# FFN 2 of a two-block fp32 kernel: six of eight weight pairs by seven products, the squares moved to ScalarE

## The chip, the cores and the metric

The kernel runs on one core of a Trainium2 chip. The metric is the device time of one execution in microseconds (us). Before the change it is 2571.99 us, the median of three runs (2571.6 to 2572.69).

## The reference

Two transformer-like blocks run one after the other on 256 tokens of width 2048, all in fp32. The change touches the last step of the second block, a feed-forward layer of width 8192, here called FFN 2, and, through shared helpers, the order of the products in the feed-forward layer of the first block (FFN 1):

```
h2 = rms_norm(x, g_ff)
x = x + jnp.square(jax.nn.relu(h2 @ w_ff1)) @ w_ff2
```

The row scale of the norm (`x_inv`) is applied behind the product, so the kernel computes relu(s * y) squared, with y = (x * g_ff) @ w_ff1 and s the scale of a token.

## The kernel before

**Precision.** fp32 is multiplied as three products of fp32r values. Each weight granule (two chunks of 128 rows by 512 columns, "granule") is split by ScalarE into a high part (`hi`, line 846) and by VectorE into a low part (`lo`, line 1504: raw minus high). TensorE then does high x high, low x high and high x low. A matmul streams 512 columns against 128x128 stationary values (a chunk of the tokens' side). The split parts lie in rings `w_hi` and `w_lo` of four granules. ScalarE may overwrite a granule's slot when TensorE has counted it as used (`gran_used`), so neither engine can be more than four granules ahead of TensorE.

**Seven products.** The first matrix of a feed-forward layer is taken for two blocks of 512 columns at once. Its 16 chunks of rows are eight units (0 to 7) of two granules. A unit gives a 2x2 block product (two token halves, two chunks, two column blocks). Done in the ordinary way (`ordinary`) it takes 8 block products, that is 24 matmuls. By a Strassen-Winograd form (`seven`) it takes 7, that is 21 matmuls, but needs sums of the weight blocks. VectorE forms T1 and T3 in one instruction (line 2026), T2 (2030) and T4 (2032) in `sums_seven`; ScalarE splits off their high parts (`hi_sums`, line 1190, two halves) and VectorE their low parts (`lo_sums`, line 2048, two halves); and three weight blocks are split in one instruction each (`hi_seven`, line 1181; `lo_blocks`, line 2039). The matching sums of the tokens' side (S1 to S4, "forms") are made once for the layer (`s_forms`, `first_forms`).

**A turn.** FFN 2 has seven turns, `block2`. Turn 0 does units 1, 3, 5, 7 by seven products (tuple `SEVEN`), turns 1 to 6 do units 0, 1, 3, 5, 7 (`FIVE`). A turn is: eight units into the accumulators in PSUM; `recombine` on VectorE (lines 2062 to 2073), whose first sum frees one pair of banks and whose last gives the two halves `gates` and `hid`; the activation; and four panels (2 to 5) of the second matrix, 16 matmuls by 3 each, with the activations of the turn before as the stationary side (`low_hi`, `low_lo`). Each panel is then added to the residual by VectorE (`add_x`, line 1942).

**The activation.** ScalarE does relu with the scale (`relu_rows`, line 1440) and VectorE multiplies once more by the scaled value (lines 2428 and 2435); VectorE flips 32x32 blocks (`flip`, line 2008), GpSimd moves them by 16 DMAs (`move`, line 767), ScalarE and VectorE split the moved rows (`hid_turn`, lines 1155 and 2001), which also frees the buffer for the next move.

**Order.** Every engine runs its own list, written out by hand and in order. Across engines only counting semaphores are waited for. VectorE's list in a steady turn, from the end of the turn before: lo(5,0), lo(5,1), sums_seven(0), lo(5,2), lo(5,3), lo_sums(0), add_x(4), sums_seven(1) with lo_blocks(0) between its first and second sum, add_x(5), lo_sums(1) first half, lo_blocks(1), lo_sums(1) second half; then the turn: units 2 and 3, hid_turn, units 4 and 5, units 6 and 7, hid_turn, lo(2,0), lo(2,1), recombine, lo(2,2), lo(2,3), multiply, flip, lo(3,0), multiply, and so on. lo(p,k) is granule k of panel p; an even unit is two lo, an odd one is sums_seven, lo_blocks, lo_sums. ScalarE's list has the same order, one step ahead: behind recombine it is relu, hi(3,0), relu, hi(3,1) to hi(3,3).

Of the kernel before, what the change touches and what calls it, by code (L numbers as in the profile page):

```python
# [38 lines left out]
P = 128  # L39
TOK = 2  # L40
# [45 lines left out]
FIVE = (0, 1, 3, 5, 7)  # L86
# [93 lines left out]
def two_blocks(nc, x, positions, attn_norm_g, w_in, b_gate, q_a_norm_g, w_q_b, kv_a_norm_g, w_kv_b,  # L180
# [50 lines left out]
    first_pair = place("first_pair", [P, 2, S], F32, act_at + 4 * 2048)  # L231
    first_sum = place("first_sum", [P, 4, P], F32, act_at + 4 * 2560)
    first_hi = place("first_hi", [P, 4, P], F32R, arena_at + 4 * 1536)
    first_lo = place("first_lo", [P, 4, P], F32R, k_rope_at)
# [243 lines left out]
    def order(five):  # L478
        return FIVE if five else SEVEN

    def sevens(i, u, five=False):

        if five:
            return i * len(FIVE) + (FIVE.index(u) - TURNS1 - 1)
        return i * len(SEVEN) + SEVEN.index(u)

    def buffer_of(u, five):

        b = order(five).index(u) % 2
        return t_sum[b], t_his[b if five else 0], t_lo[b]  # L490
# [8 lines left out]
    with block:  # L499
# [336 lines left out]
        def _(act):  # L836
# [347 lines left out]
            def hi_sums(u, i, five=False, halves=range(2)):  # L1184

                t, t_high, _ = buffer_of(u, five)
                act.wait_ge(t_used, sevens(i, u, five) + (1 if five and u else 2))
                for h in halves:
                    act.wait_ge(t_sum_ready, sevens(i, u, five) * 2 + (h + 1))
                    nc.scalar.activation(t_high[:, 2 * h:2 * h + 2], t[:, 2 * h:2 * h + 2], ACT.Copy  # L1190
                                         ).then_inc(t_hi_ready, 1)
# [19 lines left out]
            def block_sigmoids(at, i):  # L1211
# [6 lines left out]
                for t in range(TOK):  # L1218
                    nc.scalar.activation(act_f[:, t, :], gates[:, 1 - t, :], ACT.Sigmoid, scale=x_inv[:, t:t + 1])
# [211 lines left out]
            hi(at, 1, 6, 8)  # L1431
            hi_ordinary(first, 0, None)
            hi_sums(1, TURNS1)
# [3 lines left out]
            def relu_rows(dst, src, b):  # L1437
# [5 lines left out]
            def block2(at, i, last=False, five=True):  # L1443
# [3 lines left out]
                for u in (2, 4, 6):  # L1447
                    hi_ordinary(at, u, None)
                    hi_seven(at, u + 1, None)
                    hi_sums(u + 1, n, five)  # L1450
                    if u == 2:
                        hid_turn(b, 0, T_FF2 - 1)
                    if u == 6:
                        hid_turn(b + 1, 4, T_FF2 - 1)
                hi(at, 2, 0, 2)
                act.wait_ge(products, n * 3 + 1)
                nc.scalar.activation(first_product, aux[:, 0, :], ACT.Copy).then_inc(product_copied, 1)
                hi(at, 2, 2, 4)
# [5 lines left out]
                hi(at, 3, 1, 4)  # L1464
                hi(at, 4, 0, 4)
                if not five:
                    act.wait_ge(s_sums_ready, 3)
                    nc.scalar.activation(first_hi[:], first_sum[:], ACT.Copy).then_inc(s_hi_ready, 1)
# [7 lines left out]
                else:  # L1476
                    nxt = At("ffn2", i + 1)
                    hi_sums(0, n + 1, True)
                    hi_seven(nxt, 0, None)
                    hi_sums(1, n + 1, True, (0,))  # L1480
                    hi_seven(nxt, 1, None)
                    hi_sums(1, n + 1, True, (1,))

            block2(At("ffn2", 0), 0, five=False)
# [9 lines left out]
        def _(dve):  # L1494
# [522 lines left out]
            def sums_seven(at, u, i, halves=True, five=False, between=lambda: None):  # L2017
# [3 lines left out]
                t = buffer_of(u, five)[0]  # L2021
                dve.wait_ge(raw_loaded[r], at.loads(p, k))
                if halves:
                    dve.wait_ge(up_loaded[r], up_loads(i, u))
                dve.wait_ge(t_used, sevens(i, u, five) + (2 if five and u == 0 else 1))
# [3 lines left out]
                between()  # L2029
# [992 lines left out]
```

## Time and profile before

| what | value |
|---|---|
| median of 3 runs | 2571.99 us |
| the profiled execution's own time | 2571.57 us |
| its span | 2569.9 us |
| TensorE busy | 2564.9 us, 100% of the span |
| TensorE weight loads busy | 2134.8 us, 83% |
| VectorE busy | 2014.7 us, 78% |
| ScalarE busy | 1450.5 us, 56% |
| GpSimd busy | 538.1 us, 21% |
| DMA | 197 GB/s read from HBM over the span |

Busy time of TensorE includes overlap of pipelined matmuls, so the distance from one matmul's start to the next says more than their durations. The span runs from the first to the last instruction; the execution's own time is 1.67 us more.

### The profile page before, as it was taken

The numbers are of one execution on the slowest core, as the hardware profiler recorded it, in microseconds if no ns is written. First come the engines' busy times: TensorE is split into PE (matmuls) and PEld (weight loads), VectorE is DVE, ScalarE is ACT, GpSimd is POOL, SyncE is SP. The second block draws the span as 40 slices with busy tenths as digits, with TensorE's granted clock in tenths as the row PEclk, the third lists the DMA queues.
The fourth block names the chain that finished last, engine by engine and source line by source line (L and its number), as shares of the span: only waits on it lengthen the run. The fifth ranks groups of instructions, "written<-read, shape, count | busy, mean of one in ns | idle before, by whom it ended". The sixth has DMA issues, their size and how long they took to land.

```text
span 2569.9 us, 34187 instructions
## 1 busy us (share of the span) xinstructions
PE 2564.9 (100%) x11501; PEld 2134.8 (83%) x11501; DVE 2014.7 (78%) x2102; ACT 1450.5 (56%) x1615; POOL 538.1 (21%) x1034
## 2 busy tenths in 40 slices
PE   9999999999999999999999999999999999999999
PEld 8888888888888888888888888888888888888888
DVE  6767888666988888888887655566679988998895
ACT  5546666445565555555554557774455555555553
POOL 2212221233111212222124120003322112211121
PEclk9999999999999999999999999999999999999999
DMA  8666766766688888888787655556666766666664
GB/s 274 210 206 212 216 194 211 251 215 209 214 238 240 247 243 240 246 246 242 236 280 238 210 183 195 174 190 213 222 202 215 229 207 222 200 222 207 216 218 155
DMA packets 291153, 564.76 MB, mean 220 GB/s; under 512 B 28512, under 2 KB 41872, under 8 KB 290544
## 3 DMA queue, kind: packets, MB, share of 16 engines
q1 hardware_dynamic: 247616, 502.25, 59.0%
q0 software_dynamic: 43264, 61.18, 10.6%
q8 instruction: 57, 0.93, 0.2%
q14 instruction: 40, 0.33, 0.0%
q10 hardware_dynamic: 176, 0.07, 0.0%
HBM read 503.75 MB, written 2.10 MB: 197 GB/s over the span
## 4 chain that ended last, share of the span: by engine, by line
PE 100%; DMA 0%; DVE 0%; ACTq 0%; issue 0%
PE pair L2496 23%; PE pair L2501 23%; PE pair L2505 23%; PE pair L2786 8%; PE aux L2786 6%; PE aux L2771 3%; PE aux L2768 3%; PE aux L2765 3%; PE pair L2765 1%; PE pair L2771 1%; PE pair L2768 1%; PE aux L2663 0%; PE aux L2658 0%; PE pair L2576 0%; PE pair L2583 0%; PE pair L2580 0%
## 5 line engine op out<-in xcount | busy, mean ns | idle before, releaser
L846 ACT ACTIVATE w_hi<-raw 128x1024 fp32r<-128x1024 f32 (+1 forms) x786 | 817.9, 1053 | 703.6 <-PE pair L2505 559.7
L1504 DVE TENSOR_TENSOR w_lo<-raw,w_hi 128x1024 fp32r<-128x1024 f32 (+1 forms) x788 | 937.1, 1214 | 333.6 <-ACT w_hi L846 314.9
L2496 PE MATMUL pair<-w_hi,lhs_hi 128*128 128x512 f32 x1568 | 422.5, 391 | 0.0
L2505 PE MATMUL pair<-w_lo,lhs_hi 128*128 128x512 f32 x1568 | 419.7, 389 | 0.0
L2501 PE MATMUL pair<-w_hi,lhs_lo 128*128 128x512 f32 x1568 | 419.4, 389 | 0.0
L767 POOL DMA_DIRECT2D arena<-arena x528 | 263.3, 604 | 664.6 <-DVE arena L2008 305.3
L2505 PEld LDWEIGHTS pair<-w_lo,lhs_hi 128*128 128x128 f32 x1568 | 294.0, 188 | 62.2 <-DVE w_lo L1504 1.0
L2501 PEld LDWEIGHTS pair<-w_hi,lhs_lo 128*128 128x128 f32 x1568 | 294.3, 188 | 61.7
L2496 PEld LDWEIGHTS pair<-w_hi,lhs_hi 128*128 128x128 f32 x1568 | 292.1, 188 | 59.7 <-issue 0.5
L2496 PE MATMUL pair<-w_hi,low_hi 128*128 128x512 f32 (+1 forms) x992 | 263.4, 387 | 0.0
L2501 PE MATMUL pair<-w_hi,low_lo 128*128 128x512 f32 (+1 forms) x992 | 262.0, 386 | 0.0
L2505 PE MATMUL pair<-w_lo,low_hi 128*128 128x512 f32 (+1 forms) x992 | 261.7, 385 | 0.0
L2501 PEld LDWEIGHTS pair<-w_hi,low_lo 128*128 128x128 f32 x992 | 185.7, 188 | 36.3
L2505 PEld LDWEIGHTS pair<-w_lo,low_hi 128*128 128x128 f32 x992 | 185.5, 188 | 36.3
L2496 PEld LDWEIGHTS pair<-w_hi,low_hi 128*128 128x128 f32 x992 | 185.5, 188 | 36.1
L1181 ACT ACTIVATE w_hi<-raw 128x1536 fp32r<-128x1536 f32 x74 | 110.3, 1490 | 160.3 <-PE aux L2786 93.9
L778 POOL DMA_DIRECT2D arena<-arena x256 | 125.5, 498 | 252.8 <-DVE arena L1550 182.7
L2048 DVE TENSOR_TENSOR t_lo<-t_sum,t_hi 128x1024 fp32r<-128x1024 f32 x148 | 174.7, 1218 | 1.4 <-issue 1.1
L1190 ACT ACTIVATE t_hi<-t_sum 128x1024 fp32r<-128x1024 f32 x148 | 150.5, 1051 | 26.0 <-PE aux L2786 18.2
L2039 DVE TENSOR_TENSOR w_lo<-raw,w_hi 128x1536 fp32r<-128x1536 f32 x74 | 130.1, 1758 | 33.0 <-ACT w_hi L1181 18.4
L787 POOL DMA_DIRECT2D xres<-sums x36 | 46.8, 1314 | 437.5 <-ACT sums L1200 398.7
L2768 PE MATMUL aux<-w_hi,lhs_lo 128*128 128x512 f32 x372 | 124.6, 389 | 0.0
(366 smaller groups left out, 3243.9 us busy)
## 6 DMA issues: line engine op xcount, KB each, us to landing
raw<-in_w_ff SPq DMA_DIRECT2D x128, 1024.0 KB, 5.2
raw<-in_w_in SPq DMA_DIRECT2D x118, 1024.0 KB, 5.5
raw<-in_w_ffn_down SPq DMA_DIRECT2D x44, 1024.0 KB, 5.1
raw<-in_w_ffn_gate SPq DMA_DIRECT2D x80, 512.0 KB, 6.7
raw<-in_w_ffn_up SPq DMA_DIRECT2D x80, 512.0 KB, 7.7
raw<-in_w_out SPq DMA_DIRECT2D x32, 1024.0 KB, 5.7
arena<-arena POOLq DMA_DIRECT2D x840, 32.0 KB, 4.4
xres<-sums POOLq DMA_DIRECT2D x36, 512.0 KB, 9.5
```

Of the source, the lines that this page charges most:

```text
L767: pool.dma_start(dst[f * 32:(f + 1) * 32, a], src[a * 32:(a + 1) * 32, f]).then_inc(moved, 16)
L778: pool.dma_start(turn_t[n % 2][f * 32:(f + 1) * 32, a], turn_x[n % 2][a * 32:(a + 1) * 32, f]).then_inc(row_moved[n % 2], 16)
L846: nc.scalar.activation(w_hi[:, at.slot(p, k), :, 0:width], raw[:, at.raw_slot(p, k), 2 * h:2 * h + 2, 0:width], ACT.Copy).then_inc(hi_read ...
L1190: nc.scalar.activation(t_high[:, 2 * h:2 * h + 2], t[:, 2 * h:2 * h + 2], ACT.Copy).then_inc(t_hi_ready, 1)
L1504: v.tensor_tensor(w_lo[:, at.slot(p, k), :, 0:n], raw[:, at.raw_slot(p, k), 2 * h:2 * h + 2, 0:n], w_hi[:, at.slot(p, k), :, 0:n].bitcast( ...
L2039: v.tensor_tensor(two_slots(w_lo, at, p, k)[:, 1:4], raw[:, at.raw_slot(p, k), 1:4], two_slots(w_hi, at, p, k)[:, 1:4].bitcast(F32), ALU.s ...
L2048: v.tensor_tensor(t_low[:, 2 * h:2 * h + 2], t[:, 2 * h:2 * h + 2], t_high[:, 2 * h:2 * h + 2].bitcast(F32), ALU.subtract).then_inc(t_lo_r ...
L2496: nc.tensor.matmul(ps[:, t, 0:n], hi_t[:, ch, tok], w_hi[:, s, c, 0:n], start=(begin or start and k == 0) and c == 0, stop=False)
L2501: nc.tensor.matmul(ps[:, t, 0:n], lo_t[:, ch, tok], w_hi[:, s, c, 0:n], start=False, stop=False)
L2505: mm = nc.tensor.matmul(ps[:, t, 0:n], hi_t[:, ch, tok], w_lo[:, s, c, 0:n], start=False, stop=stop and 2 * k + c == (end or kch) - 1)
L2768: nc.tensor.matmul(bank[t, w], lhs_lo[:, ch, tok], w_hi[:, s, w, :], start=False, stop=False)
L2786: mm = nc.tensor.matmul(bank, s, t, start=fresh and first and a, stop=last and z)
```

## The change

- In FFN 2, turn 0 does units 1, 3, 5, 6, 7 by seven products (the new `FIVE`), turns 1 to 6 do 0, 1, 3, 5, 6, 7 (`SIX`). Unit 6 is no longer ordinary. Forms for units 0 and 1 are made apart (`pair_forms`), that for unit 1 at the end of the stage before turn 0.
- In `seven` (FFN 1 too) the product with B21 comes third and gives both granules back after 9 matmuls, not 12; T1 and T3 come next and wait only for the first half of the low sums; the product with T2, now `second()`, comes behind them (in a turn's last unit, before them).
- ScalarE does relu and then the square of it in place (`relu_squares`); VectorE's four multiplications in a turn go away.
- VectorE's order: hid_turn comes between the two lo of unit 4; only lo(2,0) comes before recombine; lo(2,1), the second hid_turn and lo(2,2) come between recombine's first sum and the others, lo(2,3) behind them; lo_blocks(0) comes behind all of sums_seven(1); add_x(5) comes behind the first half of lo_sums(1).
- TensorE waits for the first hid_turn before panel 2's first two granules and for the second before the others.

```diff
-FIVE = (0, 1, 3, 5, 7)
+FIVE = (1, 3, 5, 6, 7)
+SIX = (0, 1, 3, 5, 6, 7)
...
-    first_hi = place("first_hi", [P, 4, P], F32R, arena_at + 4 * 1536)
-    first_lo = place("first_lo", [P, 4, P], F32R, k_rope_at)
+    one_hi = place("one_hi", [P, 4, P], F32R, arena_at + 4 * 1536)
+    one_lo = place("one_lo", [P, 4, P], F32R, k_rope_at)
...
+    zero_hi = place("zero_hi", [P, 4, P], F32R, arena_at + 4 * 2048)
+    zero_lo = place("zero_lo", [P, 4, P], F32R, arena_at + 4 * 2560)
...
+            def relu_squares(rows):
                 for t in range(TOK):
-                    nc.scalar.activation(dst[:, t, :], src[t], ACT.Relu, scale=x_inv[:, t:t + 1])
+                    nc.scalar.activation(rows[:, t, :], rows[:, t, :], ACT.Relu, scale=x_inv[:, t:t + 1])
+                act.drain()
+                nc.scalar.activation(rows, rows, ACT.Square)
                 act.drain().then_inc(act_ready, 1)
...
                 act.wait_ge(gates_ready, n + 1)
-                relu_rows(act_f, [gates[:, 1, :], gates[:, 0, :]], b + 2)
+                relu_squares(gates)
                 hi(at, 3, 0, 1)
-                act.wait_ge(hid_ready, b + 4)
-                relu_rows(gates, [hid[:, 0, :], hid[:, 1, :]], b + 3)
+                relu_squares(hid)
                 hi(at, 3, 1, 4)
...
@@ VectorE, recombine and block2 @@
                 v.tensor_tensor(hid, q0[:], first_product.unsqueeze(1).broadcast_to([P, 2, N]), ALU.add)
                 dve.drain().then_inc(evac_done, 1)
+                between()
                 dve.wait_ge(products, i * 3 + 3)
...
-                unit_pair(at, 2, n, False, five)
+                lo_ordinary(at, 2)
+                sums_seven(at, 3, n, units)
+                lo_blocks(at, 3)
+                lo_sums(3, n, units)
+                p, k = unit(4)
+                lo(at, p, k, k + 1)
                 hid_turn(b)
-                unit_pair(at, 4, n, False, five)
-                unit_pair(at, 6, n, False, five)
-                hid_turn(b + 1, 4)
-                lo(at, 2, 0, 2)
-                recombine(at, n, 0, five)
-                lo(at, 2, 2, 4)
+                sums_seven(at, 5, n, units)
+                lo(at, p, k + 1, k + 2)
+                lo_blocks(at, 5)
+                lo_sums(5, n, units)
+                for u in (6, 7):
+                    sums_seven(at, u, n, units)
+                    lo_blocks(at, u)
+                    lo_sums(u, n, units)
+                lo(at, 2, 0, 1)
+                def second_half():
+                    lo(at, 2, 1, 2)
+                    hid_turn(b + 1, 4)
+                    lo(at, 2, 2, 3)
+                recombine(at, n, 0, units, second_half)
+                lo(at, 2, 3, 4)
                 dve.wait_ge(act_ready, b + 3)
-                for t in range(TOK):
-                    v.scalar_tensor_tensor(act_f[:, t, :], gates[:, 1 - t, :], x_inv[:, t:t + 1],
-                                           act_f[:, t, :], ALU.mult, ALU.mult)
-                dve.drain().then_inc(hid_ready, 1)
-                flip(b + (2 + T_FF2), by_chunk(act_f), n_split=1)
-                lo(at, 3, 0, 1)
...
+                flip(b + (2 + T_FF2), by_chunk(gates), n_split=1)
+                lo(at, 3, 0, 4)
...
                     add_x(at, 4, 2 * N)
-                    sums_seven(nxt, 1, n + 1, False, True, lambda: lo_blocks(nxt, 0))
+                    sums_seven(nxt, 1, n + 1, SIX)
+                    lo_blocks(nxt, 0)
+                    lo_sums(1, n + 1, SIX, (0,))
                     add_x(at, 5, 3 * N)
-                    lo_sums(1, n + 1, True, (0,))
                     lo_blocks(nxt, 1)
...
@@ TensorE, seven @@
                 mm = product(aux[:, 0, :], tokens(0, c), block_of(B12), True)
...
-                pe.wait_ge(t_lo_ready, sevens(i, u, five) * 2 + 2)
-                mm = product(q0[:, 1, :], form(S2), sum_of(T2), True)
...
-                product(aux[:, 3, :], form(S4), block_of(B21), five).then_inc(gran_used, 2)
+                product(aux[:, 3, :], form(S4), block_of(B21), fresh).then_inc(gran_used, 2)
+                if last:
+                    second().then_inc(products, 1)
+                if u == 0:
+                    bank_free(at, 1)
+                pe.wait_ge(t_lo_ready, sevens(i, u, units) * 2 + 1)
...
+                else:
+                    second()
```

## Rows read from the trace of the kernel before

**Rows 1.** Busy time of each engine and of the weight loads over the whole span

```profile
PE 2564.9 (100%) x11501; PEld 2134.8 (83%) x11501; DVE 2014.7 (78%) x2102; ACT 1450.5 (56%) x1615; POOL 538.1 (21%) x1034
```

**Rows 2.** Stretches: start:end, length, busy of PE, PEld, DVE, ACT, POOL, clock, DMA

```profile
4.00:6.00 2.00, 0.91 (x5) 0.60 (x5) 0.07 (x1) 0.00 (x0) 0.00 (x0) 1.00 0.99 311
...
2105.28:2189.00 83.72, 83.72 (x370) 69.25 (x370) 75.52 (x71) 45.25 (x45) 15.67 (x32) 1.00 0.67 213
```

**Rows 3.** Timeline of TensorE: start, us, line, out<-in; the start of turn 0 and of turn 2

```profile
1936.40 0.61 PE L2765 MATMUL aux<-w_hi,lhs_hi 128*128 128x512 f32 x2
...
2104.44 0.39 PE L2786 MATMUL aux<-w_hi,lhs_hi 128*128 128x512 f32 x1
...
2105.80 0.39 PE L2786 MATMUL pair<-t_hi,first_hi 128*128 128x512 f32 x1
...
2108.60 0.39 PE L2786 MATMUL aux<-t_hi,lhs_hi 128*128 128x512 f32 x1
...
2139.88 0.39 PE L2786 MATMUL aux<-w_hi,lhs_hi 128*128 128x512 f32 x1
...
2144.64 1.07 PE L2496 MATMUL pair<-w_hi,low_hi 128*128 128x512 f32 x4
```

**Rows 4.** Timeline of VectorE in turn 2, with the idle time before an instruction

```profile
2110.02 2.35 DVE L1504 TENSOR_TENSOR w_lo<-raw,w_hi 128x1024 fp32r<-128x1024 f32 x2
2112.29 1.22 DVE L2026 TENSOR_TENSOR t_sum<-raw 128x1024 f32<-128x1024 f32 x1
...
2115.36 1.76 DVE L2039 TENSOR_TENSOR w_lo<-raw,w_hi 128x1536 fp32r<-128x1536 f32 x1 [0.27 <-issue]
2117.04 2.35 DVE L2048 TENSOR_TENSOR t_lo<-t_sum,t_hi 128x1024 fp32r<-128x1024 f32 x2
2119.31 1.22 DVE L2001 TENSOR_TENSOR low_lo<-arena,low_hi 128x1024 fp32r<-128x1024 f32 x1
...
2129.72 2.47 DVE L1504 TENSOR_TENSOR w_lo<-raw,w_hi 128x1024 fp32r<-128x1024 f32 x2
...
2135.18 1.76 DVE L2039 TENSOR_TENSOR w_lo<-raw,w_hi 128x1536 fp32r<-128x1536 f32 x1 [0.27 <-issue]
...
2144.16 1.22 DVE L2065 TENSOR_TENSOR arena<-pair,arena 128x1024 f32<-128x1024 f32 x1 [0.40 <-PE pair L2786]
```

**Rows 5.** Timeline of VectorE at the end of turn 2

```profile
2173.13 1.23 DVE L1504 TENSOR_TENSOR w_lo<-raw,w_hi 128x1024 fp32r<-128x1024 f32 x1 [0.53 <-ACT w_hi L846]
...
2183.38 1.22 DVE L2026 TENSOR_TENSOR t_sum<-raw 128x1024 f32<-128x1024 f32 x1 [0.19 <-issue]
```

**Rows 6.** Timeline of ScalarE behind recombine in turn 2

```profile
2148.47 1.34 ACT L1440 ACTIVATE arena<-arena,small 128x512 f32<-128x512 f32 x2 [3.66 <-DVEq L2077]
2149.98 1.06 ACT L846 ACTIVATE w_hi<-raw 128x1024 fp32r<-128x1024 f32 x1 [0.17 <-issue]
```

**Rows 7.** Timeline of ScalarE before FFN 2: a square, a copy and the next table load

```profile
1909.54 0.64 ACT L862 ACTIVATE mix<-xres 128x512 f32<-128x512 f32 x1
...
1910.42 2.96 ACT L846 ACTIVATE w_hi<-raw 128x1024 fp32r<-128x1024 f32 x3 [0.15 <-issue]
1913.39 1.28 ACT L855 ACT_TABLE_LOAD   x1
```

**Rows 8.** Timeline of VectorE in turn 0

```profile
1967.72 1.76 DVE L2039 TENSOR_TENSOR w_lo<-raw,w_hi 128x1536 fp32r<-128x1536 f32 x1 [0.19 <-issue]
...
1993.35 0.69 DVE L2402 TENSOR_TENSOR first_pair<-lhs_hi,lhs_lo 128x512 f32<-128x512 f32 x1
...
1995.48 3.50 DVE L1504 TENSOR_TENSOR w_lo<-raw,w_hi 128x1024 fp32r<-128x1024 f32 x3
...
2003.95 0.65 DVE L2449 TENSOR_TENSOR first_lo<-first_sum,first_hi 128x512 fp32r<-128x512 f32 x1
```

**Rows 9.** Timeline of VectorE in the last turn: the split that a weight load waits for

```profile
2521.75 1.23 DVE L2001 TENSOR_TENSOR last_lo<-arena,last_hi 128x1024 fp32r<-128x1024 f32 x1 [1.56 <-ACT last_hi L1155]
```

**Rows 10.** Timeline of the weight loads: the load that waits for it

```profile
2523.03 0.76 PEld L2496 LDWEIGHTS pair<-w_hi,last_hi 128*128 128x128 f32 x4 [0.23 <-DVE last_lo L2001]
```

More of the change, by code:

```diff
@@ L1182, in hi_seven, with hi_sums @@
                                      ).then_inc(hi_ready, 2)
[L1184 to L1189, printed above, removed]
+            def hi_sums(u, i, units=SEVEN):
+                t, t_high, _ = buffer_of(u, units)
+                act.wait_ge(t_used, sevens(i, u, units) + (2 if units == SEVEN else 1))
+                for h in range(2):
+                    act.wait_ge(t_sum_ready, sevens(i, u, units) * 2 + (h + 1))
                     nc.scalar.activation(t_high[:, 2 * h:2 * h + 2], t[:, 2 * h:2 * h + 2], ACT.Copy
@@ L1441, in relu_rows, with block2 @@
                 act.drain().then_inc(act_ready, 1)
-            def block2(at, i, last=False, five=True):
+            def block2(at, i, last=False, units=SIX):
                 n = i + TURNS1
                 b = i * 2 + NB1
[L1447 to L1455, printed above, removed]
+                hi_ordinary(at, 2, None)
+                hi_seven(at, 3, None)
+                hi_sums(3, n, units)
+                act.wait_ge(gran_used, at.gran(0) + SPLIT)
+                hid_turn(b, 0, T_FF2 - 1)
+                hi_ordinary(at, 4, None)
+                hi_seven(at, 5, None)
+                hi_sums(5, n, units)
+                hi_seven(at, 6, None)
+                hi_sums(6, n, units)
+                hid_turn(b + 1, 4, T_FF2 - 1)
+                hi_seven(at, 7, None)
+                hi_sums(7, n, units)
+                hi(at, 2, 0, 1)
@@ L1464, in block2 @@
                 hi(at, 3, 1, 4)
+                if units == FIVE:
+                    act.wait_ge(s_sums_ready, 4)
+                    nc.scalar.activation(zero_hi[:], zero_sum[:], ACT.Copy).then_inc(s_hi_ready, 1)
                 hi(at, 4, 0, 4)
-                if not five:
-                    act.wait_ge(s_sums_ready, 3)
-                    nc.scalar.activation(first_hi[:], first_sum[:], ACT.Copy).then_inc(s_hi_ready, 1)
                 if last:
@@ L2446, in block2 @@
                     hid_turn(b + 2, 0, (last_hi, last_lo))
-                if not five:
-                    dve.wait_ge(s_hi_ready, 3)
-                    v.tensor_tensor(first_lo[:], first_sum[:], first_hi[:].bitcast(F32), ALU.subtract)
+                if units == FIVE:
+                    dve.wait_ge(s_hi_ready, 4)
+                    v.tensor_tensor(zero_lo[:], zero_sum[:], zero_hi[:].bitcast(F32), ALU.subtract)
                     dve.drain().then_inc(s_ready, 1)
@@ L2752, in _, with ordinary @@
             gemm(at, 1, wide)
-            def ordinary(at, u, five=False):
+            def ordinary(at, u, units=SEVEN):
                 p, k0 = unit(u)
@@ L2800, in sum_of, with second @@
                 def sum_of(f):
-                    _, t_high, t_low = buffer_of(u, five)
+                    _, t_high, t_low = buffer_of(u, units)
                     return t_high[:, f, :], t_low[:, f, :]
+                def second():
+                    pe.wait_ge(t_lo_ready, sevens(i, u, units) * 2 + 2)
+                    return product(q0[:, 1, :], form(S2), sum_of(T2), True)
                 pe.wait_ge(hi_ready, at.gran(p, k) + 2)
```

210 lines of the change are left out of this document (111 added, 99 removed).

## Prediction

> **What bounds the kernel now.** I read the busy shares first [rows 1]: TensorE is busy for the whole span, its weight loads for 83% of it, VectorE for 78%. The list of TensorE's own waits is empty over all of FFN 2. So between its first microseconds and its last, TensorE never stands still for another engine: matmuls set the time, and every other engine counts only through its margin. The stretch of one turn says how much VectorE has left: 75.52 us busy of 83.72, ScalarE 45.25 [rows 2].
>
> The timeline of TensorE gives the rate [rows 3]. A turn has 5 x 21 + 3 x 24 + 192 = 369 matmuls. From 2139.88 to 2144.64 there are 21, 0.2267 us each. The 12 whose stationary side is a form kept in `first_hi` or `first_lo` go from 2105.80 to 2108.60, 0.2333 each. 369 x 0.2267 + 12 x 0.0066 = 83.72, the whole turn.
>
> Then I read VectorE's timeline as a queue, in order, and took the distance from a start to the next start as an item's cost [rows 4, 5]: two lo 2.27 (2110.02 to 2112.29), so one 1.14; sums_seven 3.07 (to 2115.36); lo_blocks 1.68 (to 2117.04); two halves of lo_sums 2.27 (to 2119.31). A unit by seven products costs VectorE 7.02 us, and TensorE 21 x 0.2267 = 4.76. An ordinary one costs VectorE 2.27 to 2.39 and TensorE 5.44. The seven form is thus cheaper only for TensorE, and today every odd unit but the first pair has an even, ordinary one beside it, so that VectorE keeps pace (9.3 us for a pair, against 10.2).
>
> **Where VectorE's lead comes from.** At 2173.13 it starts lo(5,1) after 0.53 idle, the last time before the next turn that it waits for ScalarE, which waits for TensorE to free a slot [rows 5]. From there to the last unit of the next turn it is one unbroken chain. TensorE fixes the chain's start, so VectorE can't get ahead by being less loaded earlier: four slots are all it may lead by. The last unit's lo_blocks start at 2135.18 and end 1.76 later, at 2136.94 [rows 4]; TensorE comes to that unit at 2139.88 [rows 3]. The margin is 2.9 us.
>
> **The change, part by part, for turns 1 to 6.**
>
> *Three matmuls fewer*: 3 x 0.2267 = 0.68 off. The forms of unit 1 move to where `first_hi` and `first_lo` lay, those of unit 0 into the same arena; if the slow rate belongs to the place, 12 more matmuls take 0.0066 more: 0.08 on. If not, 0. I take 0.08, so 0.60 off a turn.
>
> The Trainium skill, "TensorE: Matmul & The Clock Gate", Back-to-back issue gap, gives 512 columns / 2.4 GHz + 2.5 ns, 215.7 ns measured. The trace has 226.7 here. By the page's figure three matmuls would be worth 0.65, not 0.68.
>
> *Unit 6 on VectorE*: 7.02 in place of 2.39 (2129.72 to 2132.11, which is 2135.18 less 3.07) [rows 4]: 4.63 on, ahead of unit 7's lo_blocks. Against it, add_x(5) moves behind a half of lo_sums and needn't wait for TensorE any more. From 2183.38 to the next turn's lo(2) was 2193.74 - 2183.38 = 10.36 (2110.02 and one turn of 83.72) and becomes 3.07 + 1.68 + 1.14 + 1.41 (add_x, 1.22 like every 1024 columns here and 0.19 of drain) + 1.68 + 1.14 = 10.11 [rows 4, 5]: 0.25 off. The work that the change takes from VectorE (four multiplications, some 2.8 us: instructions of 512 columns take 0.69 [rows 8]) and the second hid_turn lie behind unit 7 in both kernels and don't help here. So unit 7's lo_blocks start at 2135.18 + 4.63 - 0.25 = 2139.56 and end at 2141.32. TensorE, without a stall, would come to unit 7 after 5 x 21 + 2 x 24 = 153 matmuls, 34.84 with the slow ones, at 2139.28; its weight load runs 0.23 ahead, 2139.05. A weight load starts about 0.05 behind the end of what it waits for: VectorE's last split in the last turn ended at 2522.98 and the load came at 2523.03 [rows 9, 10]. **Stall 2141.37 - 2139.05 = 2.32 us.** Smaller stalls at unit 0 (lo_blocks(0) behind all of sums_seven(1) ends at 2188.21, where the load wants to go at 2187.93; then add_x(5)) are parts of it, for TensorE is as late at unit 7 as VectorE makes it.
>
> *Second half of unit 7's sums*: `second()` comes after 9 matmuls there, load at 2141.37 + 2.04 = 2143.41; the second half of lo_sums ends at 2139.56 + 1.68 + 1.14 + 1.22 = 2143.60. **Stall 0.24.**
>
> *Behind unit 7*: VectorE does the second half of the sums, lo(2,0), and the first sum of recombine when TensorE has its product (2144.76), then lo(2,1), hid_turn, lo(2,2), 1.33 + 3.41, so the second sum starts at 2149.50; before it was 2144.16. From there to ScalarE's relu were 4.31 us (2144.16 to 2148.47) [rows 4, 6]: relu at 2153.8. Two relu with their drain are 1.51 (2148.47 to 2149.98) [rows 6]. The square of 1024 columns isn't in the trace. A square of 512 takes 0.64, two relu of 512 take 1.34 and a copy of 1024 1.06 [rows 6, 7]. I take a copy's 1.05 + 0.17 for the drain; the bounds are 1.05 and 1.28 (two squares of 512). hi(3,0) starts at 2156.54 and ends at 2157.60. TensorE wants it for panel 3 at 2141.37 + 21 x 0.2267 + 0.24 + 48 x 0.2267 = 2157.25: **stall 0.40.** The next relu and square stand before hi(3,1): 2157.51 + 2.73 + 1.06 = 2161.30, and TensorE's load wants to go at 2157.65 + 12 x 0.2267 = 2160.37: **stall 0.98.** Today the two relu hide: hi(3,0) starts at 2149.98 and panel 3 comes at 2144.64 + 10.88 = 2155.52. Behind hi(3,1) ScalarE and VectorE catch up within the panel.
>
> Sum of a turn: 2.32 + 0.24 + 0.40 + 0.98 - 0.60 = **+3.34 us**, six times: +20.0.
>
> **Turn 0.** No lo of unit 0 by seven products, but the same unit 6, and VectorE has the form of unit 1 to make before the turn: pair_forms 2.13 (1993.35 to 1995.48, today's `first_forms`), its low part 0.65, and 0.1 for an instruction split in two [rows 8]. VectorE's timeline has no wait of note from 1910 on, so all of it is delay: 1967.72 + 4.63 + 2.13 + 0.65 + 0.1 = 1975.23, ended 1976.99. TensorE starts the turn at 1936.40 [rows 3] and comes to unit 7 after 156 matmuls, load at 1971.62. Stall 5.42, then as above 0.24 + 1.38, less 0.60: **+6.4 us**.
>
> **FFN 1** changes only in order. Its last unit's T2 product is three matmuls, 0.68 later, which moves the first sum of recombine but not the second, which waits for TensorE anyway (0.40 idle in the like place of FFN 2 [rows 4]). I cost it at 0; were that cover gone, the sum could be late by at most 0.7 us where the panel behind it has more. The moved waits of TensorE for hid_turn cost 0: the first is met some 25 us earlier, the second about 3.5 us before panel 2's third granule.
>
> Total 20.0 + 6.4 = 26.4 on the profiled execution's 2571.57: 2598.0; the median is 0.4 above that execution: **2598.5 us**, 1.0% slower.
>
> **Rivals.** (a) *VectorE has room enough, no stall.* Its busy time in a turn would be 75.52 + 4.4 - 2.8 = 77.1 of 83.1 us, which speaks for it [rows 2]; against it is that its idle time lies in the panels, behind the point where the slots bind. It needs 2.9 us of margin to hold against 4.4 us of added queue; it decides at a margin of 0 at unit 7. Then seven turns give 7 x -0.60 = -4.2: 2567.8, no measurable change (0.2%, 5.1 us, is about what a measurement of this kernel can tell). Chance 0.07. (b) *Only VectorE's queue stalls TensorE; ScalarE has hi(3,0) and hi(3,1) in time*, if recombine runs earlier than I put it: 7 x 1.38 = 9.7 less, 2589. 0.13. (c) *The granted clock falls after the stalls.* It is 1.00 in every stretch, also where TensorE was idle for more than half of 2 us at the start [rows 2]; no row here is at 1.2 GHz. Were one panel in each turn run at half the rate, 10.9 x 7 = 76 us: 2675. 0.04. The Trainium skill, same page, HAM oscillation, says that idle gaps between bursts of matmuls can put the clock back to half; that rule would make (c) come true, and the trace so far doesn't bear it out for short gaps. (d) *A table load at each change between square and relu or copy*, two or more a turn on ScalarE's chain at 1.28 each [rows 7]: 2.6 or more a turn, 2616. The square, the copy behind it and no load between them speak against it. 0.02. The Trainium skill, "ScalarE activation tables: per-element evaluation and per-set limits", What a function is on this engine, says that two functions in one set need no switch, which fits. (e) The forecast, 2592 to 2606: 0.74.
>
> **Range.** Below, (b) in full with a smaller turn 0, 2586; above, squares of 1.28 (+0.23 twice in seven turns, 3.2) and half a microsecond a turn that I have missed, 2605 and a little: 2607. Slower has (b) to (e), 0.93; no change 0.05; faster 0.02, since even with no stall the gain is under the bound.
>
> **What would show it.** Right: TensorE's list of waits in FFN 2 names VectorE (`w_lo` of line 2039 or its new number) with some 2 us seven times, about 5 in turn 0 spread over its units, and ScalarE's `w_hi` twice in a turn at panel 3; turns of 87.1 us; VectorE idle for a like sum in the panels. Wrong: turns of 83.1 (a), turns of 85.7 with no wait for ScalarE (b), a clock below 1.00 (c), table loads in FFN 2 (d). The prediction falls if VectorE's chain from lo(5,1) on has a place where it gains on TensorE that I didn't see.

## The result, and the profile after

The changed kernel takes 2599.82 us (median of 4 runs, 2599.69 to 2600.42), the kernel before it in the same runs 2571.8 (4 runs, 2571.4 to 2572.69). The ratio is 1.0109, with a 95% interval of 1.0097 to 1.0121: 28 us slower. The forecast was 2598.5 us, in a range of 2586 to 2607. The profiled execution took 2600.42 us, its span is 2598.7, that is 28.8 more than before.

The page of the changed kernel, part 1 (busy time of each engine), and of part 4 the shares of the chain that ended last:

```profile
PE 2574.9 (99%) x11480; PEld 2129.4 (82%) x11480; DVE 2029.1 (78%) x2109; ACT 1470.9 (57%) x1637; POOL 536.5 (21%) x1034
...
PE 77%; DVE 11%; DVEq 4%; issue 4%; ACT 2%; DMA 1%; ACTq 0%; SPq 0%
```

TensorE's share fell by only one point, and VectorE's share is the same 78% as before. The averages say nothing; the chain says it: 15% of the span now runs over VectorE and its queue. The list of waits of TensorE's weight loads over FFN 2, which had one entry of 0.2 us before [rows 10], says where; these are its six longest entries (microseconds in total, times, longest):

```profile
PEld aux L2818 <- DVE w_lo L2051: 12.1, 10, 1.8
PEld pair L2528 <- ACT w_hi L852: 8.9, 12, 1.0
PEld aux L2818 <- issue: 3.6, 3, 2.6
PEld aux L2818 <- DVEq L2401: 2.8, 1, 2.8
PEld pair L2818 <- issue: 2.4, 5, 0.5
PEld pair L2818 <- DVE t_lo L2060: 2.0, 6, 0.4
```

Line 2051 is `lo_blocks`, 852 is `hi`, 2060 `lo_sums`, 2818 the matmul of `seven` and 2528 that of a panel. Turn 2 now begins at 2117.71. TensorE's timeline at its unit 7 and at panel 3:

```profile
2152.77 0.39 PE L2818 MATMUL aux<-t_lo,lhs_hi 128*128 128x512 f32 x1
2154.53 0.50 PE L2818 MATMUL aux<-w_hi,lhs_hi 128*128 128x512 f32 x1 [1.37 <-DVE w_lo L2051]
...
2169.63 1.07 PE L2537 MATMUL pair<-w_lo,low_hi 128*128 128x512 f32 x4
2170.70 1.20 PE L2528 MATMUL pair<-w_hi,low_hi 128*128 128x512 f32 x4
...
2172.64 1.07 PE L2537 MATMUL pair<-w_lo,low_hi 128*128 128x512 f32 x4
2174.29 1.20 PE L2528 MATMUL pair<-w_hi,low_hi 128*128 128x512 f32 x4 [0.58 <-ACT w_hi L852]
```

From 2152.77 to 2154.53 are 1.76 us where 0.23 would do: a stall of 1.53. At panel 3 the distance from the start of four matmuls to the next is 1.07 and 1.65 where four take 0.91: stalls of 0.16 and 0.74. Behind each of the three the next start comes about 0.11 late too. VectorE's timeline just before unit 7, and behind it the two first sums of recombination:

```profile
2145.70 1.76 DVE L2051 TENSOR_TENSOR w_lo<-raw,w_hi 128x1536 fp32r<-128x1536 f32 x1 [0.27 <-issue]
2147.38 2.35 DVE L2060 TENSOR_TENSOR t_lo<-t_sum,t_hi 128x1024 fp32r<-128x1024 f32 x2
2149.65 1.22 DVE L2039 TENSOR_TENSOR t_sum<-raw 128x1024 f32<-128x1024 f32 x1
...
2152.71 1.76 DVE L2051 TENSOR_TENSOR w_lo<-raw,w_hi 128x1536 fp32r<-128x1536 f32 x1 [0.27 <-issue]
2154.39 2.35 DVE L2060 TENSOR_TENSOR t_lo<-t_sum,t_hi 128x1024 fp32r<-128x1024 f32 x2
...
2157.80 1.22 DVE L2074 TENSOR_TENSOR arena<-pair,arena 128x1024 f32<-128x1024 f32 x1
...
2162.64 1.22 DVE L2078 TENSOR_TENSOR arena<-pair,arena 128x1024 f32<-128x1024 f32 x1
```

Unit 6 and unit 7 are 7.01 us apart (2145.70 to 2152.71), with no wait for another engine. `lo_blocks` of unit 7 ends at 2154.47 and the matmul starts at 2154.53. These rows answer to [rows 4]. ScalarE's timeline behind recombination, which answers to [rows 6]:

```profile
2166.94 1.34 ACT L1448 ACTIVATE arena<-arena,small 128x512 f32<-128x512 f32 x2 [7.96 <-DVEq L2090]
2168.35 1.06 ACT L1450 ACTIVATE arena<-arena 128x1024 f32<-128x1024 f32 x1
2169.58 1.06 ACT L852 ACTIVATE w_hi<-raw 128x1024 fp32r<-128x1024 f32 x1 [0.17 <-issue]
2170.55 1.32 ACT L1448 ACTIVATE arena<-arena,small 128x512 f32<-128x512 f32 x2
2171.94 1.06 ACT L1450 ACTIVATE arena<-arena 128x1024 f32<-128x1024 f32 x1
2173.18 3.90 ACT L852 ACTIVATE w_hi<-raw 128x1024 fp32r<-128x1024 f32 x4 [0.17 <-issue]
```

hi(3,0) ends at 2170.64 and TensorE begins panel 3 at 2170.70. The square of 1024 columns takes 1.06 us, with no table load beside it.

**Where the 28.8 us lie**, from the start of one turn to the next. 0.45 stand ahead of FFN 1: its first matmul starts at 660.78 where it was 660.33, and over all the traces of this study it starts anywhere from 660.07 to 661.21. FFN 1 itself, from there to the end of its last panel, takes 647.36 in both. From that end to the start of FFN 2 are 629.98, before 628.71: +1.27. Turn 0 takes 92.87, before 84.32: +8.55. Turns 1 to 5 take 86.72, 86.79, 87.24, 86.83 and 86.88, each 83.72 before: +15.86. From the start of turn 6 to the end are 133.30, before 130.58: +2.72. Turn 3 is the longest of them: VectorE waits there for 1.45 us for a DMA ahead of its second flip, at 2274.47, and TensorE comes to turn 4 with a stall of 0.61 where the others have 0.15.

### The profile page after: what moved, and what is told of

It is laid out like the page before. It is cut to its first block, busy times and chain, and to the rows that moved or that the text cites. A ratio compares the mean times of both kernels' runs of the same rounds, so it can differ in the third digit from the quotient of the medians.

```text
span 2598.7 us, 34318 instructions
## 1 busy us (share of the span) xinstructions
PE 2574.9 (99%) x11480; PEld 2129.4 (82%) x11480; DVE 2029.1 (78%) x2109; ACT 1470.9 (57%) x1637; POOL 536.5 (21%) x1034
## 3 DMA queue, kind: packets, MB, share of 16 engines
q0 software_dynamic: 43264, 61.18, 10.4%
## 4 chain that ended last, share of the span: by engine, by line
PE 77%; DVE 11%; DVEq 4%; issue 4%; ACT 2%; DMA 1%; ACTq 0%; SPq 0%
PE pair L2528 19%; PE pair L2537 19%; PE pair L2533 19%; PE pair L2818 4%; PE aux L2818 3%; PE aux L2803 2%; PE aux L2800 2%; PE aux L2797 2%; DVEq L2041 2%; DVE t_lo L2060 2%; DVE w_lo L1517 2%; DVE t_sum L2039 2%; ACT w_hi L852 1%; DVE t_sum L2042 1%; DVE t_sum L2044 1%
## 5 line engine op out<-in xcount | busy, mean ns | idle before, releaser
L1517 DVE TENSOR_TENSOR w_lo<-raw,w_hi 128x1024 fp32r<-128x1024 f32 (+1 forms) x774 | 921.4, 1215 | 338.8 <-ACT w_hi L852 320.3
L852 ACT ACTIVATE w_hi<-raw 128x1024 fp32r<-128x1024 f32 (+1 forms) x772 | 800.5, 1052 | 641.7 <-PE pair L2537 532.6
L1187 ACT ACTIVATE w_hi<-raw 128x1536 fp32r<-128x1536 f32 x81 | 120.6, 1489 | 146.8 <-PE aux L2818 60.8
L1196 ACT ACTIVATE t_hi<-t_sum 128x1024 fp32r<-128x1024 f32 x162 | 164.4, 1051 | 51.3 <-PE aux L2818 37.1
L2060 DVE TENSOR_TENSOR t_lo<-t_sum,t_hi 128x1024 fp32r<-128x1024 f32 x162 | 191.2, 1219 | 0.4
L2051 DVE TENSOR_TENSOR w_lo<-raw,w_hi 128x1536 fp32r<-128x1536 f32 x81 | 142.4, 1758 | 34.8 <-ACT w_hi L1187 18.9
L2800 PE MATMUL aux<-w_hi,lhs_lo 128*128 128x512 f32 x330 | 110.5, 389 | 0.0
```

The lines of the kernel that those rows point to most:

```text
L852: nc.scalar.activation(w_hi[:, at.slot(p, k), :, 0:width], raw[:, at.raw_slot(p, k), 2 * h:2 * h + 2, 0:width], ACT.Copy).then_inc(hi_read ...
L1517: v.tensor_tensor(w_lo[:, at.slot(p, k), :, 0:n], raw[:, at.raw_slot(p, k), 2 * h:2 * h + 2, 0:n], w_hi[:, at.slot(p, k), :, 0:n].bitcast( ...
L2051: v.tensor_tensor(two_slots(w_lo, at, p, k)[:, 1:4], raw[:, at.raw_slot(p, k), 1:4], two_slots(w_hi, at, p, k)[:, 1:4].bitcast(F32), ALU.s ...
L2060: v.tensor_tensor(t_low[:, 2 * h:2 * h + 2], t[:, 2 * h:2 * h + 2], t_high[:, 2 * h:2 * h + 2].bitcast(F32), ALU.subtract).then_inc(t_lo_r ...
L2800: nc.tensor.matmul(bank[t, w], lhs_lo[:, ch, tok], w_hi[:, s, w, :], start=False, stop=False)
```

## The experiments

Each kernel was timed beside the kernel before on the same chip. The ratios are to that kernel. It took 2571.8 us beside the changed kernel and 2572.17, 2572.82 and 2572.14 beside the three groups of experiments, so a difference of 1 us between medians of two groups is no sign of an edit; the lengths of turns are from one trace of each kernel.

**Unit 6 the ordinary way in turns 1 to 6** (turn 0 stays as changed). Beside this, buffers and their waits go by five units, as they did before.

```
-SIX = (0, 1, 3, 5, 6, 7)
+SIX = (0, 1, 3, 5, 7)
...
+                if 6 not in units:
+                    lo_ordinary(at, 6)
```

> The changed kernel, with unit 6 done the ordinary way again in turns 1 to 6 (turn 0 as changed). Theory (VectorE's queue ahead of the last unit makes the stall at unit 7): 369 matmuls a turn, the stall of 1.5 to 1.6 us at unit 7 is gone, those at panel 3 (0.28 and 0.86 together 1.1 us) stay, because recombination still begins with TensorE's second product. A turn of 84.9 in place of 86.9, six times -1.9: 2588. Rival (the new order of VectorE's list or the moved squares make the stalls, not unit 6): 3 more matmuls in six turns and nothing gained, 2603. Rival (unit 6 accounts for all of it, panel 3 too): turns of 83.8, 2581.

Measured: 2592.36 us, 1.0078 (1.0063 to 1.0092). A turn is 85.60. The stall at unit 7 is gone in all six turns; turn 2 has 1.16 at panel 3 (0.26 + 0.09 and 0.68 + 0.13) and 0.56 at unit 0. I had expected 84.9, because I had left out the stalls at unit 0; with them 83.80 + 1.16 + 0.56 = 85.5. So in turns 1 to 6 unit 6 makes the stall at unit 7, and it doesn't make those at panel 3: both rivals of the expectation fall. Turn 3 is 0.7 longer than that, on which more below.

**The granules ahead of the squares.**

```
                 hi(at, 2, 1, 4)
+                hi(at, 3, 0, 2)
                 act.wait_ge(gates_ready, n + 1)
                 relu_squares(gates)
-                hi(at, 3, 0, 1)
                 relu_squares(hid)
-                hi(at, 3, 1, 4)
+                hi(at, 3, 2, 4)
```

> The changed kernel, with ScalarE's hi(3,0) and hi(3,1) ahead of both pairs of relu and square. Theory (ScalarE's relu and square, 2.6 us a pair, stand ahead of granules that TensorE wants): the two stalls at panel 3 go, 1.1 us in each of seven turns, the stall at unit 7 stays as it is: 2599.8 - 8 = 2592. Rival (recombination late on VectorE is the cause, whatever ScalarE's order): no change, 2599.8. Rival (what is gained at panel 3 comes back at unit 7, since VectorE's queue sets both): also 2599.8, but with a stall of 2.6 at unit 7.

Measured: 2592.09 us, 1.0079 (1.0064 to 1.0093), 7.7 less than the changed kernel; turns of 85.6, but for turn 3 with 86.87. Both stalls at panel 3 are gone in all turns, that at unit 7 stays 1.5 in the steady ones. That 7.7 is so near the 8 forecast is in part luck: a steady turn gains 1.1 to 1.2, but turn 3 gains 0.4 and turn 0 3.3, for in this trace the clock doesn't fall in turn 0, as it did in the changed kernel's (1.6). ScalarE's timeline in turn 2 of this kernel:

```profile
2158.28 1.06 ACT L852 ACTIVATE w_hi<-raw 128x1024 fp32r<-128x1024 f32 x1 [3.62 <-PE pair L2537]
2161.00 1.07 ACT L852 ACTIVATE w_hi<-raw 128x1024 fp32r<-128x1024 f32 x1 [1.66 <-PE pair L2537]
2162.63 1.34 ACT L1448 ACTIVATE arena<-arena,small 128x512 f32<-128x512 f32 x2 [0.56 <-DVEq L2090]
```

The two granules fit into time in which ScalarE stood idle for 7.96 us before. The order was the fault, not the square by itself.

**The squares alone**, in the kernel before.

```
                 for t in range(TOK):
                     nc.scalar.activation(dst[:, t, :], src[t], ACT.Relu, scale=x_inv[:, t:t + 1])
+                act.drain()
+                nc.scalar.activation(dst, dst, ACT.Square)
                 act.drain().then_inc(act_ready, 1)
```

> The kernel before, with only this: relu and then its square on ScalarE, VectorE's four multiplications gone. Theory (the square costs nothing as long as recombination isn't late): hi(3,0) would end near 2152.3 of before's turn 2 where TensorE wants it at 2155.5, hi(3,1) near 2156 against 2158.2: no change, 2571.8 within 1. Rival (ScalarE's squares cost TensorE their time at panel 3 by themselves): +1.1 a turn, 2579.5.

Measured: 2573.48 us, 1.0005 (0.9996 to 1.0014); every steady turn is 83.72. hi(3,0) ends at 2152.15, as I had put it. The one stall in FFN 2, 0.58 + 0.11, is behind the panels of the last turn, where TensorE waits for the last activation. The four multiplications taken from VectorE brought nothing either.

**The order of products alone**, in the kernel before.

```
+                product(aux[:, 3, :], form(S4), block_of(B21), five).then_inc(gran_used, 2)
+                if last:
+                    pe.wait_ge(t_lo_ready, sevens(i, u, five) * 2 + 2)
+                    product(q0[:, 1, :], form(S2), sum_of(T2), True).then_inc(products, 1)
...
+                pe.wait_ge(t_lo_ready, sevens(i, u, five) * 2 + 1)
                 product(q1[:, 1, :], form(S1), sum_of(T1), True)
```

> The kernel before, with only the new order of products in both feed-forward layers (B21 third, T2 behind T1 and T3 except in the last unit). Theory (the order costs nothing, neither in FFN 1 nor in FFN 2): 2571.8 within 1. Rival (it is what made the stalls of 1.2 us behind FFN 1): 2573, with TensorE waiting for parts of the tokens' side near 1310 to 1320.

Measured: 2573.34 us, 1.0002 (0.9993 to 1.0011), no change by the times. But the trace has the stretch from FFN 1 to FFN 2 at 630.29 us, against 628.71; in the run with the squares alone it is 628.73, and in all twelve traces with the new order it is 629.93 to 630.49. The rival of the expectation is what came: TensorE now waits three times between 1307 and 1321, twice for `lhs_lo`, a part of the tokens' side. Two of its weight loads in this kernel:

```profile
1308.98 0.77 PEld L2501 LDWEIGHTS pair<-w_hi,lhs_lo 128*128 128x128 f32 x4 [0.62 <-DVE lhs_lo L1557]
...
1314.89 0.76 PEld L2501 LDWEIGHTS pair<-w_hi,lhs_lo 128*128 128x128 f32 x4 [0.51 <-DVE lhs_lo L1557]
```

The delay begins with ScalarE's wait for weights near 1290, here in the kernel before and then in this one:

```profile
1290.39 1.06 ACT L846 ACTIVATE w_hi<-raw 128x1024 fp32r<-128x1024 f32 x1 [3.14 <-DMA raw<-in_w_ffn_down]
```

```profile
1291.85 2.01 ACT L846 ACTIVATE w_hi<-raw 128x1024 fp32r<-128x1024 f32 x2 [4.64 <-DMA raw<-in_w_ffn_down]
```

The load was issued at the same time (1279.90 and 1279.89) and lands 1.5 us later; from issue to landing it takes 10.4 us in the two traces with the old order and 11.6 to 12.0 in the twelve with the new one. In the first 2 us the DMA engines are busy for a share of 0.48 where it was 0.82, and for 0.81 or more in the rest. So the new order brings this; by what it does so is open.

**A dose ahead of unit 7, and the same behind it.** One low part of 1024 columns is computed twice on VectorE (`lo_twice`), in the one kernel the second granule of unit 4, in the other the first of panel 4.

```
-                lo(at, p, k + 1, k + 2)
+                lo_twice(at, p, k + 1)
```

> The changed kernel, with one low part (second granule of unit 4, 1024 columns, 1.14 us in the queue and a drain of 0.1) computed twice on VectorE, ahead of unit 7 in every turn. Theory (every us ahead of unit 7 is paid one for one): +1.2 in each of seven turns, 2608. Rival (VectorE has 9 us a turn to spare, its amount of work doesn't matter): 2599.8.

Measured: 2611.37 us, 1.0152 (1.0138 to 1.0165), 11.6 more than the changed kernel where I had expected 8.4. The kernel before took 2572.82 beside this one and 2571.8 beside the changed kernel, so by the differences to it the dose costs 10.5. Turns 1, 2, 4 and 5 are 88.02, 88.07, 88.07 and 88.16, each 1.2 to 1.3 more than in the changed kernel, as the theory says; in turn 2 the stall at unit 7 is 2.12, and one of 0.57 is new at unit 6. Turn 0 doesn't show the price by its length: its stalls at units 6 and 7 are 1.0 longer in all, but it takes 92.39 where it took 92.87, since the clock doesn't fall there. The clock, which fell once in the changed kernel, fell twice here, in turn 3 (89.93) and in the last turn, and that is most of what the total has above the theory's 8.4. These are stretches of 1 us (busy shares with counts, the granted clock, DMA) behind the stall at unit 7 in turn 2 and in turn 3:

```profile
2158.00:2159.00 1.00, 1.00 (x6) 0.83 (x5) 1.00 (x2) 0.37 (x1) 0.00 (x0) 1.00 0.16 33
2159.00:2160.00 1.00, 1.00 (x6) 0.56 (x4) 1.00 (x2) 1.00 (x2) 0.00 (x0) 1.00 0.72 147
```

```profile
2246.00:2247.00 1.00, 1.00 (x3) 0.77 (x3) 1.00 (x2) 0.00 (x0) 0.00 (x0) 0.50 0.09 23
2247.00:2248.00 1.00, 1.00 (x4) 0.75 (x3) 1.00 (x2) 0.70 (x2) 0.00 (x0) 0.50 0.70 137
```

> The changed kernel, with one low part (first granule of panel 4) computed twice on VectorE, the same 1.2 us, but in the panels, ahead of a place where VectorE stands idle for 1.3 us waiting for ScalarE. Theory (only the place counts): no change, 2599.8 within 1. Rival (VectorE's total counts): +1.2 a turn, 2608.

Measured: 2601.49 us, 1.0111 (1.0096 to 1.0127), 1.7 more, and 0.65 more against the kernel before beside each. Turns 2 to 5 are 86.93, 86.93, 86.89 and 86.97, within 0.15 of the changed kernel but for turn 3, which is 0.3 shorter. What it costs stands in turns 0 and 1 (93.10 and 88.02, 1.5 more together). In turn 0 VectorE makes the forms of unit 0 too, and behind the dose it waits for TensorE or ScalarE for only 0.3 us, so TensorE comes to turn 1 with a stall of 2.14 in place of 0.86, and its clock falls behind that one. One and the same instruction thus costs 1.2 us a steady turn in one place and 0.15 or less in the other, where VectorE has a wait to fill: the place in the queue counts, not the load.

**Turn 0 as before, with four units by seven products.** The forms of units 0 and 6 are both made in turn 0's panels.

```
-            block2(At("ffn2", 0), 0, units=FIVE)
+            block2(At("ffn2", 0), 0, units=FOUR)
...
-            pair_forms(2, one_pair, one_sum)
...
                 add_x(at, 2, 0)
+                if units is FOUR:
+                    pair_forms(12, one_pair, one_sum)
```

> The changed kernel, with turn 0 at units 1, 3, 5, 7 by seven products as before the change; the forms of units 0 and 6 are both made in turn 0's panels, nothing but the four units' forms ahead of it. Theory (turn 0 pays for unit 6, for the forms made ahead of it and for what waits behind them on VectorE): turn 0 from 92.9 to 85.5, the rest unchanged: 2592.4. Rival (a second set of forms, 2.8 us, is too much for VectorE's idle time in turn 0's panels): up to 2.8 us more at the start of turn 1, 2595. Rival (turn 0 lost its time to the clock and a late transfer): 2598 or more.

Measured: 2602.08 us, 1.0115 (1.0099 to 1.0131): not faster. My account of turn 0 fell in part. Units 0 to 6 now run without a stall. So the changed kernel's stall at unit 1 came from VectorE's list ahead of the turn; its small one at unit 6 (0.29) can be that unit's own. But turn 0 takes 94.24, by the time alone the last rival's, and ScalarE's timeline says why:

```profile
1971.92 1.06 ACT L1160 ACTIVATE low_hi<-arena 128x1024 fp32r<-128x1024 f32 x1 [6.75 <-DMA arena<-arena]
1972.89 1.47 ACT L1186 ACTIVATE w_hi<-raw 128x1536 fp32r<-128x1536 f32 x1
...
2006.19 0.63 ACT L1483 ACTIVATE one_hi<-one_sum 128x512 fp32r<-128x512 f32 x1 [2.83 <-DVEq L2419]
```

The change had also put ScalarE's second hid_turn ahead of unit 7's granules. In turn 0 the transfer that it needs ends too late, and unit 7 stands in the queue behind it: 2.32. The other wait was mine: one_hi ahead of panel 4's granules, which stalls TensorE for 2.34. Both stalls were followed by half the clock, 1.6 us each.

**Both moved**: ScalarE's second hid_turn behind unit 7, one_hi and its forms behind panel 4's granules.

```
-                hid_turn(b + 1, 4, T_FF2 - 1)
                 hi_seven(at, 7, None)
                 hi_sums(7, n, units)
+                hid_turn(b + 1, 4, T_FF2 - 1)
```

> As the run with turn 0 at four units, with two things moved: ScalarE's second hid_turn comes behind unit 7 in every turn (as before the change), and the forms of unit 6 are made and split behind panel 4's granules. Theory (turn 0 stalled at unit 7 because ScalarE stood waiting for a transfer ahead of unit 7's granules, and at panel 4 because it stood waiting for the forms): turn 0 from 94.2 to 86, the other turns as in the changed kernel (86.8): 2593. Rival (a late transfer holds turn 0 wherever ScalarE waits for it): turn 0 at 92 or more, 2599 or more.

Measured: 2598.46 us, 1.0103 (1.0088 to 1.0119), 5.5 over the expectation. The two stalls are gone, which confirms their causes and refutes the rival; turn 0 is 89.19. But TensorE comes to turn 1 with a stall of 3.80: the second set of forms, 2.1 us and its low part, stands on VectorE ahead of turn 1's first granules. The rival of the run before, "too much for VectorE's idle time", is what holds here. Turn 1 is 87.96, half the clock at its start included.

**Four units in turn 0 and the granules ahead**, first without the two moves just told and then with them ("the kernel of the run before it" in the second expectation is the one above, with both moved).

> The changed kernel with both mends: turn 0 at four units by seven products, and hi(3,0), hi(3,1) ahead of relu and square. Theory: the two add up, 2599.8 - 7.4 - 8 = 2584.4, and what is left over the kernel before is the stall at unit 7 in turns 1 to 6. Rival (one of the two gives its gain back at unit 7): 2590 or more.

Measured: 2593.77 us, 1.0082 (1.0068 to 1.0096), 9.4 over the expectation. The rival's number came, but not for its reason: the stall at unit 7 is still 1.53 in turn 2, and turns 2, 4 and 5 are 85.60, 85.59 and 85.71. What is missing stands in turn 0 (90.71), with 2.28 at unit 7, 1.28 at panel 4 and 2.49 at the start of turn 1, behind which the clock fell.

> The kernel of the run before it in this list, and hi(3,0), hi(3,1) ahead of relu and square: unit 6 by seven products in turns 1 to 6, everything else that was found mended. Theory: turns of 85.6 (1.5 at unit 7, 0.5 at unit 0, 0.2 at T2 above the 83.1 that TensorE's matmuls take), turn 0 at 85: 2585. Rival (the mends push VectorE's work into unit 7): turns above 86, 2588 or more.

Measured: 2589.76 us, 1.0069 (1.0055 to 1.0083). Turns 2, 4 and 5 are 85.60, 85.66 and 85.71, as expected. Turn 0 (87.30, with a stall of 2.98 at its end), turn 1 (86.50) and turn 3 (87.12) are not, and they make most of the 4.8 over the expectation.

**The same with unit 6 the ordinary way in all turns.** Edit as in the first experiment, and no form of unit 6.

> The same with unit 6 done the ordinary way in all turns: units 0, 1, 3, 5, 7 by seven products as in the kernel before, with the squares on ScalarE, the new order of products and VectorE's new list. Theory (unit 6 and the granules behind the squares account for all but small waits at unit 0): turns of 84.4, turn 0 of 84.3, and 1.5 for the stretch behind FFN 1: 2577. Rival (the new lists cost by themselves): turns of 85 or more, 2581 or more. Rival (nothing is left): 2572.

Measured: 2579.55 us, 1.0028 (1.0018 to 1.0039); steady turns of 84.29, turn 0 of 84.71. The 2.5 us over my number stand mostly in turn 3 (85.88), where VectorE stands before the flip of the second half, and in a stall of 1.18 behind the panels of the last turn, where TensorE waits for the last activation (`last_lo`). Two lines of VectorE's waits in turn 3:

```profile
DVE arena L2021 <- DMA arena<-arena: 2.6, 1, 2.6
...
DVE arena L2021 <- ACTq L1448: 1.3, 1, 1.3
```

GpSimd begins its 16 DMAs 3.1 us later in turn 3 than in turn 2, reckoned from the turn's start: 2246.67 less 2191.14 against 2159.28 less 2106.85. In the kernel before it does so too, 3.1 us later in turn 3 than in turn 4 (2241.16 less 2188.16 against 2321.78 less 2271.88), and there nothing waits for it. The new list has no room for it. Why GpSimd is late there is open. So with unit 6 back, the new order, lists and squares leave 7.4 us: in the trace 1.24 behind FFN 1, 0.4 in turn 0, about 0.6 at unit 0 in each of turns 1 to 5, 1.6 more in turn 3, and 1.3 for the last activation.

**The forms 32 bytes further on.**

```
+    at_byte[0] += 32
     k_rope_at = at_byte[0]
```

> The changed kernel, with 32 bytes left free ahead of the arena, so that it and the place of one_lo begin 32 bytes further on. Theory (the matmuls with a form kept there run 233.3 ns apart for where the form lies): 24 a turn go to 226.7, 1.1 us in all, 2598.7, and the spacing in the trace says it plainly. Rival (the rate belongs to something else, such as the kind of operand): spacing 233.3 as before, 2599.8.

Measured: 2600.32 us, 1.0109 (1.0093 to 1.0124), against 2599.82. TensorE's timeline of unit 1 in turn 2, in the changed kernel and then in this one, from its first matmul with a form to the one behind its twelfth:

```profile
2124.36 0.39 PE L2818 MATMUL aux<-w_hi,one_hi 128*128 128x512 f32 x1
...
2127.16 0.39 PE L2818 MATMUL aux<-t_hi,lhs_hi 128*128 128x512 f32 x1
```

```profile
2124.74 0.39 PE L2819 MATMUL aux<-w_hi,one_hi 128*128 128x512 f32 x1
...
2127.46 0.39 PE L2819 MATMUL aux<-t_hi,lhs_hi 128*128 128x512 f32 x1
```

2.80 / 12 = 0.2333 us apart and 2.72 / 12 = 0.2267: the slow rate belongs to where the form lies. And the kernel gains nothing by it, for the turns are 86.76, 86.84, 87.23, 86.79 and 86.93. The stall at unit 7 grew from 1.53 to 1.65 in turn 2. A TensorE that comes earlier to unit 7 only waits longer.

## Why the prediction was right, step by step

*Steady turns.* Forecast 87.06, measured 86.79 in turn 2: +3.07 for +3.34. VectorE's queue ahead of unit 7 was forecast at 2.32 in all, and measured are 1.53 + 0.11 at unit 7 and 0.55 at unit 0: 2.19. That smaller stalls at unit 0 would be parts of it held. The second half of the sums: 0.24 forecast, 0.07 + 0.11 measured. hi(3,0): 0.40 forecast, 0.16 + 0.12 measured. hi(3,1): 0.98 forecast, 0.74 + 0.12 measured. With 0.60 off these make 2.91; the other 0.16 is spread. The mechanism of the first was shown by taking unit 6 away and by the dose, that of the last two by the granules moved ahead.

*The three matmuls fewer and the form's place.* 0.68 off and 0.08 on are right as rates, and the second is shown to belong to the place by the shift of 32 bytes. In this kernel neither changes the end of a turn's units, as VectorE sets it: the forecast had this, since it took the stall from VectorE's end.

*Turn 0.* Forecast +6.4, measured +8.55. The stalls ahead of and at unit 7 are 2.54 + 0.11, 0.29 and 2.40, 5.3 in all where I had 5.42. The place held in part: the first stands at unit 1, where TensorE waits for a pair of banks that VectorE's multiplication for the stage before frees late. It ends at 1946.08 and the matmul starts at 1946.16; the weight load names that queue (DVEq L2401) in the list of waits. That the sum came so near is in part luck, for 0.5 of it is a wait of VectorE for ScalarE that I didn't have (below). Panel 3 has 1.00 for 1.38, and at the second half of the sums, 0.24 in the forecast, no wait shows. I left out two things: the clock, 1.6 behind the stall of 2.40, and 0.87 at the start of turn 1.

*FFN 1 at 0* is wrong in its size: nothing inside FFN 1, but 1.27 behind it, over the 0.7 that I gave as the most. The step looked at recombination and not at the transfers of the next stage; why the load lands later there is open.

*A wait that I did not name*: ScalarE's second hid_turn ahead of unit 7. It costs nothing in the steady turns, since VectorE is later still (`lo_blocks` of unit 7 does not wait for ScalarE in turn 2), but in turn 0 it binds as soon as VectorE is faster. In the changed kernel's turn 0 VectorE waits 0.5 us for it.

*The rivals.* (a) is excluded by the waits, (b) by the two stalls at panel 3, (d) by a square of 1.06 with no load beside it. (c) came true on a small scale: one fall in this execution, at a cost of 1.6 us and not for a panel of each turn. I had also read the clock wrongly. The row of 4 to 6 us says 1.00 [rows 2], but the 128-column matmuls of line 2557 start 213 ns apart there and until 9.1 us, and 111 ns apart from 9.3 us on: TensorE ran at half rate at the start, and the trace has no record of the clock before 9.2 us. So that row did not speak against a fall. The Trainium skill, "TensorE: Matmul & The Clock Gate", HAM oscillation, says that gaps between bursts of matmuls can bring the clock back to half; the traces agree that it can happen, and they show a price of 1.6 us for one fall.

No kernel tried here is faster than the one before. With unit 6 by seven products it is 2589.76 at best, without it 2579.55 of the changed lists, against 2572.14 beside them.

## What to carry to other kernels

Price work moved to an engine that is not the bound by its place in that engine's queue: start where the queue last waits for the engine that sets the time, add up to where its result is wanted, and compare. Here 22% of VectorE's time was free, and 4.6 us went into one chain that had a margin of 2.9. Of each function put on another engine ask what stands behind it in that engine's list: two copies that fit into an idle stretch were worth 7.7 us of the 28, some of it luck with the clock. A saving on the bound engine is worth nothing ahead of a point where it waits for another: with the faster form matmuls the stall at unit 7 grew.

## What the runs showed of the hardware that I had not expected

The granted clock behind a stall in FFN 2, stretches of 1 us in turn 0 of the changed kernel, after TensorE had stood for 2.40 us:

```profile
1980.00:1981.00 1.00, 1.00 (x4) 0.81 (x3) 1.00 (x2) 0.85 (x2) 0.00 (x0) 0.50 0.61 84
...
1982.00:1983.00 1.00, 1.00 (x4) 0.76 (x3) 0.34 (x1) 0.23 (x1) 0.00 (x0) 0.50 1.06 414
...
1984.00:1985.00 1.00, 1.00 (x6) 0.82 (x5) 0.99 (x1) 0.78 (x1) 0.00 (x0) 1.00 0.01 4
```

0.50 is the lower level, 1.2 GHz. Six to eight matmuls then start 0.427 us apart in place of 0.2267; with the partly slow ones at either end each such fall costs 1.6 us. Over the changed kernel and all experiments there are 23 stalls of 2.07 us or more in FFN 2; 12 of them were followed by this and 11 were not, with the same length on both sides (2.10 and 2.12, 2.58 and 2.59). None of the stalls of 1.91 us and less was. So in these runs the length of a stall of 2.07 us or more doesn't tell whether the clock falls behind it; what does is open, and such a fall can only be counted in as a chance.

Matmuls with a form from the arena or from the place of `one_lo` as stationary operand run 233.3 ns apart in place of 226.7, and those of `one_hi` and `one_lo` run at 226.7 when both begin 32 bytes further on; no other shift was tried. And behind each stall the next matmul starts 0.08 to 0.11 us late too, so that a stall costs that much more than its wait.
